# Two transformer layers on one core: splitting x before it is squared, and splitting two weight units earlier

## The chip, the core and the metric

The kernel runs on one core of a Trainium2 chip. Its time is the device time in microseconds (us) of one execution. A core has TensorE (PE, the matrix engine, with PEld for its weight loads), VectorE (DVE), ScalarE (ACT), GpSimd (POOL) and SyncE (SP), which run side by side and wait for each other on semaphores. Transfers from and to memory are issued from the queues of SP, ACT and POOL.

## The reference

Two layers, 512 positions, model width 1024. In each layer x is normed, projected by `w_in` into queries, keys and values of three attention branches, compressed latent inputs of a second attention, and gates; two attentions follow, a merge, an output projection with a residual, and a squared-ReLU MLP of width 4096 with a residual. A last norm ends it.

```python
def rms_norm(x, g):
    y = xf * lax.rsqrt(jnp.mean(xf * xf, axis=-1, keepdims=True) + EPS)
    return (y * g)
...
for l in range(DEPTH):                       # DEPTH = 2
    xn = rms_norm(x, attn_norm[l])
    (nsa_q, kv_c, kv_s, kv_w, nsa_g, cq, ckv, k_rope_raw, gate_a, gate_b) = split_cols(xn @ w_in[l])
    o_a = nsa_attention(...)                 # compressed, selected and window branches
    o_b = mla_attention(...)
    merged = sigmoid(gate_a) * (o_a @ nsa_w_o[l]) + sigmoid(gate_b) * (o_b @ mla_w_o[l])
    x = x + merged @ w_out[l]
    hn = rms_norm(x, mlp_norm[l])
    x = x + square(relu(hn @ w_up[l])) @ w_down[l]
return rms_norm(x, final_norm)
```

## The kernel before

**Tiles.** x lies transposed: eight rows m of 128 features by 512 positions. Weights come in units of 128x1024 numbers, each loaded as float32 into one of two buffers of `stage`. Each operand is split into a rounded part (hi) and the rest (lo), and a product is three matmuls, hi*hi, hi*lo, lo*hi (lines 1375 to 1377). ACT makes the hi part of a weight unit (line 587), DVE the lo part (line 911) or, for some units, POOL (line 487). A unit has one of two slots in `wsplit`, so its split waits until the unit two before it has been used (`s_wused`), and SP loads the next unit into a buffer when its lo part is done (`s_wlo`).

**The norm.** The rows x times gain go into the projections unscaled (`xg`, hi by ACT on line 594, lo by DVE on line 915), and the factor 1/rms is multiplied into the results afterwards. For it ACT squares a row (line 593), DVE adds up the eight squares (line 922, `s_sqadd`), TensorE sums over features with eight small instructions (`mean_square`, line 1395), ACT takes the root (line 598), DVE inverts it and puts it on a diagonal (lines 928, 931), TensorE spreads it over all partitions (`spread`, line 1400), and ACT copies it to `rs` (line 602).

**The order of a layer.** Each engine has its own program, written out in order, and does nothing out of turn. TensorE's first projections are KC and VC (keys and values of the compressed branch), KS (keys of the selected branch), V0 (first half of the values, line 1426), KW, V1, then the rest of PREFIX. KC is unit 0, VC unit 1, KS unit 2, V0 unit 3. `mean_square` stands behind KC and `spread` after five of the eight row steps of VC. V0 waits for `rs` and for its own unit.

In ACT's program, `rs` is followed by `swap` of KC (the rotation of keys, line 623), which waits for DVE's multiplications with the tables times `rs` (lines 1195, 1196, 961), and only then by the hi part of V0's unit; its lo part is POOL's (line 487). A line of PREFIX makes this order, for u = 1, behind all that u = 0 does:

```python
if u in BN and item != ("GATE", FIRST_GATE - 1):
    split_hi(l, BIG[BN[u] + 2])
```

**Around a layer.** Before the loop over layers ACT issues the loads of x and splits unit 0 whole, and then per row squares and splits x; DVE adds a square and makes the lo part of a row in turns. The last eight projections of a layer (`down`, line 1337 adds them to x) prepare the next layer's rows in the same way, and split the next layer's unit 0. Unit 1 is split at the start of the loop's body (`split_hi(l, 1)`, `split_lo(l, 1)`). After the second layer the same code runs with a padded unit of zeros, and the final norm follows.

Of the kernel before, what the change touches and what calls it, by code (L numbers as in the profile page):

```python
# [9 lines left out]
ALU = mybir.AluOpType  # L10
# [191 lines left out]
def build(nc, units, units_n, params, x_in, tables, cf32, cmasks, gates_dram, out):  # L202
    ctx = ExitStack()
    with ctx:
# [72 lines left out]
        def sems(*names):  # L277
            return [sem(n) for n in names]
# [81 lines left out]
        s_params = sem("s_params")  # L360
        s_x = sems("s_x0", "s_x1", "s_x2", "s_x3")
        s_w = sems("s_w0", "s_w1")
# [54 lines left out]
        def _(sp):  # L417
# [166 lines left out]
        def _(act):  # L584
# [3 lines left out]

            def square(n, m, x_ready, gain):
                act.wait_ge(s_gfree, x_ready)  # L590
                if m >= 3:
                    act.wait_ge(s_sqadd, n * KT + (m - 1))
                act.activation(F[:, m % 2 if m > 0 else 2, :], x[:, m, :], ACT.Square).then_inc(s_sq, 1)
                act.activation(xg[:, 0, m, :], x[:, m, :], ACT.Copy, scale=gain).then_inc(s_xhi, 1)

            def root(n):
# [6 lines left out]

            for i in range(4):
                act.dma_start(x[:, 2 * i:2 * i + 2, :], x_in[:, 2 * i:2 * i + 2, :]).then_inc(s_x[i], 16)
            act.wait_ge(s_eps, 1)
            act.activation(nmx[:, 0:1], eps, ACT.Sqrt)
            split_hi(0, 0)
            act.wait_ge(s_params, 16)
            for m in range(KT):  # L610
                act.wait_ge(s_x[m // 2], 16)
                square(0, m, GFREE0 - KT + (m + 1), par_all[:, PR_ATTN + m:PR_ATTN + m + 1])
            with act.Fori(0, L) as l:
# [285 lines left out]
                for m in range(KT):  # L899
                    if m < KT - 1:  # L900
                        split_hi(l, NU - KT + m + 2)
                    square(l * 2 + 2, m, (l + 1) * NG + (GFREE0 - KT + m + 1), nextgain[:, m:m + 1])
            root(L * 2)

        @block.vector
        def _(dve):
# [9 lines left out]

            def norm_sum(n, m, gain):
                dve.wait_ge(s_sq, n * KT + (m + 1))
                if m > 0:
                    if m > 1:  # L920
                        dve.wait_ge(s_sqadd, n * KT + m)
                    dve.tensor_tensor(F[:, 2, :], F[:, 2, :], F[:, m % 2, :], ALU.add).then_inc(s_sqadd, 2 if m == 1 else 1)
                dve.wait_ge(s_xhi, n * KT + (m + 1))
                rest(xg[:, 1, m, :], x[:, m, :], gain, xg[:, 0, m, :]).then_inc(s_xlo, 1)

            def norm_diagonals(n):
# [9 lines left out]
            dve.wait_ge(s_params, 16)  # L936
            split_lo(0, 0)
            for m in range(KT):
                norm_sum(0, m, par_all[:, PR_ATTN + m:PR_ATTN + m + 1])
            dve.wait_ge(s_const, 48)  # L940
            dve.tensor_copy(constb[:, :, :].rearrange("p c n -> p (c n)"), F[:, 4, 0:3 * P]).then_inc(s_masks, 1)
            with dve.Fori(0, L) as l:
# [238 lines left out]
                chain.restart()  # L1181
                split_lo(l, 1)
                dve.wait_ge(s_xlo, l * 16 + 8)
                dve.tensor_copy(nextgain[:, :], par_all[:, bass.ds(l * NPAR + NPAR, KT)])
                dve.tensor_copy(par[:, 0:PR_QN], par_all[:, bass.ds(l * NPAR, PR_QN)])
                dve.tensor_scalar(par[:, PR_QN:PR_KVN], par_all[:, bass.ds(l * NPAR + PR_QN, 2)], MLA_SCALE, None, ALU.mult)
                dve.tensor_copy(par[:, PR_KVN:NPAR], par_all[:, bass.ds(l * NPAR + PR_KVN, NPAR - PR_KVN)]).then_inc(s_par, 1)
                dve.wait_ge(s_par, l + 1)
                norm_diagonals(l * 2)
                for u, item in enumerate(PREFIX):  # L1190
                    name, i = item
                    if u == 0:
                        split_lo(l, BIG[2])
# [179 lines left out]
        def _(pe):  # L1373
# [29 lines left out]
            with pe.Fori(0, L) as l:  # L1403
                def unit(u):
                    split_done(pe, l, u)
# [151 lines left out]
                def gate_ahead(i):  # L1557

                    project(("GATE", i), (lambda k: compressed_scores(i - 3, k)) if i in (3, 4) else None)

                for item in PREFIX:
                    name, i = item
                    if name == "V":
                        pe.wait_ge(s_rs, l * 2 + 1)
                        values_of(i)
                    elif name == "W1":
                        hidden(i)
                    elif name == "W2K":
                        compressed_keys()
                    elif name == "W2V":  # L1570
                        continue
                    elif name == "GATE":
                        gate_ahead(i)
# [315 lines left out]
```

## Time and profile before

| | before |
|---|---|
| median of 3 runs | 1552.65 us (1551.73 to 1553.31) |
| the profiled execution | 1552.64 us, span 1550.8 us |
| TensorE busy | 1509.0 us, 97% |
| DVE, ACT, POOL busy | 892.3, 721.3, 429.5 us |
| mean granted clock of TensorE | 0.994 |
| first matmul | 9.74 us after the span's start |

Matmuls are pipelined and their ends are modelled, so a row's duration (0.39 us for 512 columns) is longer than the step from one start to the next (0.23 us). A granted clock of 1.00 is 2.4 GHz, 0.50 is 1.2 GHz. What counts for the time is when TensorE starts, where it then stands, and what is left after its last matmul.

### The profile page before, as it was taken

To read this page: it belongs to the slowest core of one execution; us is meant where nothing else is said; L and a number is where in the kernel's file an instruction comes from. 1 tells how busy PE (TensorE), PEld (TensorE's weight loads), DVE (VectorE), ACT (ScalarE), POOL (GpSimd) and SP (SyncE) were. 2 spreads that over 40 slices of the span, in tenths; PEclk is the share of its full clock that TensorE was granted. 3 is DMA by queue.
4 is the path that set the end of the run, shared out by engine and by line. 5 is a ranking of instruction groups with operands and counts; after the bars stand their busy time and mean duration, and the time that the engine had idled before them with its cause. 6 is when DMAs were issued, how large, how long until landed. Compare 5 with 4: busy or idle time off the path is not lost.

```text
span 1550.8 us, 23233 instructions
## 1 busy us (share of the span) xinstructions
PE 1509.0 (97%) x7376; PEld 1259.9 (81%) x7376; DVE 892.3 (58%) x1551; ACT 721.3 (47%) x1312; POOL 429.5 (28%) x444
## 2 busy tenths in 40 slices
PE   6999999999999999999999999999999999999996
PEld 5888888888888888888888788787878888888885
DVE  6765755766654444535556757566675535354455
ACT  6753777874432222222366547777644212222232
POOL 1301666685010100101021036767720101010110
PEclk9999999999999999999999999999999999999998
DMA  5333212125332222323323422122352332322223
GB/s 193 109 125 127 89 68 76 42 89 172 101 95 96 95 95 95 100 93 101 101 72 134 153 79 82 56 69 64 99 171 90 97 102 96 99 95 95 95 95 109
DMA packets 43528, 155.55 MB, mean 100 GB/s; under 512 B 5312, under 2 KB 5312, under 8 KB 43424
## 3 DMA queue, kind: packets, MB, share of 16 engines
q1 hardware_dynamic: 37440, 134.23, 26.1%
q0 software_dynamic: 5408, 17.95, 3.5%
q10 hardware_dynamic: 576, 2.10, 0.4%
q8 instruction: 50, 0.82, 0.2%
q14 instruction: 54, 0.44, 0.1%
HBM read 143.78 MB, written 10.49 MB: 99 GB/s over the span
## 4 chain that ended last, share of the span: by engine, by line
PE 82%; issue 8%; DVE 3%; POOL 3%; ACT 2%; DMA 1%; DVEq 0%; POOLq 0%; ACTq 0%
PE G L1375 13%; PE G L1377 13%; PE G L1376 13%; PE O L1377 8%; PE O L1375 8%; PE O L1376 8%; PE O L1648 3%; PE T L1624 3%; PE S L1599 2%; PE T L1375 2%; PE T L1376 2%; PE T L1377 2%; POOL wsplit L487 1%; PE O L1450 1%; ACT wsplit L587 0%
## 5 line engine op out<-in xcount | busy, mean ns | idle before, releaser
L587 ACT ACTIVATE wsplit<-stage 128x1024 fp32r<-128x1024 f32 x229 | 242.3, 1058 | 610.6 <-PE G L1377 280.7
L911 DVE TENSOR_TENSOR wsplit<-stage,wsplit 128x1024 fp32r<-128x1024 f32 x181 | 262.6, 1451 | 70.8 <-ACT wsplit L587 64.1
L1375 PE MATMUL G<-xg,wsplit 128*128 128x512 f32 x592 | 238.9, 403 | 12.1 <-DVE xg L915 10.6
L580 POOL TENSOR_TENSOR F<-Y 128x512 f32<-128x512 f32 x64 | 68.4, 1069 | 637.3 <-DVE Y L1327 637.3
L1376 PE MATMUL G<-xg,wsplit 128*128 128x512 f32 x592 | 231.8, 392 | 0.0
L1377 PE MATMUL G<-xg,wsplit 128*128 128x512 f32 x592 | 231.8, 392 | 0.0
L487 POOL TENSOR_TENSOR wsplit<-stage,wsplit 128x1024 fp32r<-128x1024 f32 x48 | 116.0, 2417 | 138.3 <-ACT wsplit L587 137.9
L1118 DVE CUSTOM_DVE_ANT_0 F<-S,F 128x512 f32<-128x512 f32 x192 | 93.7, 488 | 101.8 <-PE S L1599 64.4
L1375 PEld LDWEIGHTS G<-xg,wsplit 128*128 128x128 f32 x592 | 111.7, 189 | 36.6 <-DVE xg L915 13.3
L742 ACT ACTIVATE F<-F,nmx 128x512 f32<-128x512 f32 x192 | 107.7, 561 | 64.9 <-DVE nmx L1118 63.0
L1377 PEld LDWEIGHTS G<-xg,wsplit 128*128 128x128 f32 x592 | 111.5, 188 | 24.5
L1376 PEld LDWEIGHTS G<-xg,wsplit 128*128 128x128 f32 x592 | 112.0, 189 | 20.8 <-issue 1.0
L1375 PE MATMUL G<-area,wsplit 128*128 128x512 f32 x320 | 124.7, 390 | 0.1
L1376 PE MATMUL G<-area,wsplit 128*128 128x512 f32 x320 | 124.5, 389 | 0.0
L1375 PE MATMUL O<-area,wsplit 128*128 128x512 f32 x320 | 124.5, 389 | 0.0
L1377 PE MATMUL G<-area,wsplit 128*128 128x512 f32 x320 | 124.5, 389 | 0.0
L1376 PE MATMUL O<-area,wsplit 128*128 128x512 f32 x320 | 124.5, 389 | 0.0
L1377 PE MATMUL O<-area,wsplit 128*128 128x512 f32 x320 | 124.5, 389 | 0.0
L1128 DVE TENSOR_TENSOR area_b<-T,area_b 128x512 fp32r<-128x512 f32 x192 | 92.8, 483 | 25.0 <-ACT area_b L737 22.6
L1375 PE MATMUL O<-xg,wsplit 128*128 128x512 f32 x256 | 99.6, 389 | 0.0
L1376 PE MATMUL O<-xg,wsplit 128*128 128x512 f32 x256 | 99.6, 389 | 0.0
L1377 PE MATMUL O<-xg,wsplit 128*128 128x512 f32 x256 | 99.6, 389 | 0.0
(258 smaller groups left out, 2991.3 us busy)
## 6 DMA issues: line engine op xcount, KB each, us to landing
stage<-units SPq DMA_DIRECT2D x230, 512.0 KB, 3.3
stage_n<-units_n SPq DMA_DIRECT2D x22, 512.0 KB, 3.5
gates<-Y POOLq DMA_DIRECT2D x32, 256.0 KB, 2.7
E<-gates POOLq DMA_DIRECT2D x24, 256.0 KB, 3.6
x<-x_in ACTq DMA_DIRECT2D x4, 512.0 KB, 7.2
F<-gates POOLq DMA_DIRECT2D x8, 256.0 KB, 3.8
out<-F SPq DMA_DIRECT2D x6, 256.0 KB, 2.7
rope<-tables POOLq DMA_DIRECT2D x1, 768.0 KB, 7.2
```

The costliest lines, as they stand in the source:

```text
L487: pool.tensor_tensor(wslot(u)[:, 1, :], staged(u), wslot(u)[:, 0, :], ALU.subtract)\
L580: pool.tensor_tensor(F[:, m % 2, :], Y[:, m % 2, :], Y[:, m % 2, :], ALU.mult)\
L587: act.activation(wslot(u)[:, 0, :], staged(u), ACT.Copy).then_inc(s_whin if u in SN else s_whi, 1)
L742: act.activation(prob(i, w), prob(i, w), ACT.Exp, bias=nmx[:, i % 4:i % 4 + 1], scale=-1.0, accum_out=sums[:, i % 4:i % 4 + 1]).then_inc(s ...
L911: dve.tensor_tensor(wslot(u)[:, 1, :], staged(u), wslot(u)[:, 0, :], ALU.subtract)\
L1118: dve.tensor_tensor_reduce(prob(i, w), score_tile(i), maskrow[:, S - w:S], -1.0, 1e38, ALU.add, ALU.min, nmx[:, i % 4:i % 4 + 1]).then_inc ...
L1128: dve.tensor_tensor(pt_view(slot, 1, qt), tp_view(j % 2, qt), pt_view(slot, 0, qt), ALU.subtract)\
L1375: pe.matmul(dst, a(0), b(0), start=first, stop=False)
L1376: pe.matmul(dst, a(0), b(1), start=False, stop=False)
L1377: return pe.matmul(dst, a(1), b(0), start=False, stop=last)
L1624: ins = pe.transpose(TP[j % 2][:, kt * P:(kt + 1) * P], prob(j, S)[:, kt * P:(kt + 1) * P], ident)
L1648: ins = pe.matmul(dst[:, kt * P:S], v, PT[:, slot, c, kt * S:(kt + 1) * S - kt * P], start=opens and c == 0, stop=closes(j) is not None an ...
```

## The change

In the part before the loop, x's first two rows are loaded one by one from ACT's queue, and SP's queue loads the parameters, unit 0 in two halves, the other six rows, and then (waiting for rows 4 and 5) unit 1; POOL issues the constants after rows 4 and 5 instead of after rows 2 and 3. ACT and DVE split all rows of x first, with unit 0's halves behind rows 0 and 1, then unit 1, and square and add up the rows last. TensorE starts KC when the first half of unit 0 is split (`s_lofirst`) and asks for the second half at its fifth row.

In the loop, unit 1 of the next layer is split at the end of the body instead of at its start, unit 0 in halves by DVE; KS's unit is split before the root; and TensorE has `mean_square` behind VC instead of behind KC, `spread` in KS instead of in VC.

```diff
@@ sync
-            for slot in range(2):
-                if slot == 1:
-                    sp.wait_ge(s_x[2], 16)
-                sp.dma_start(stage[:, slot, :], units[slot]).then_inc(s_w[slot], 16)
+            sp.dma_start(par_all[:, :], params).then_inc(s_params, 16)
+            sp.dma_start(stage[:, 0, 0:512], units[0][:, 0:512]).then_inc(s_wfirst, 16)
+            sp.dma_start(stage[:, 0, 512:1024], units[0][:, 512:1024]).then_inc(s_w[0], 16)
+            for i in range(1, 4):
+                sp.dma_start(x[:, 2 * i:2 * i + 2, :], x_in[:, 2 * i:2 * i + 2, :]).then_inc(s_x[i + 1], 16)
             sp.wait_ge(s_x[3], 16)
+            sp.dma_start(stage[:, 1, :], units[1]).then_inc(s_w[1], 16)
+            sp.wait_ge(s_x[4], 16)
@@ gpsimd
-            pool.dma_start(par_all[:, :], params).then_inc(s_params, 16)
-            pool.wait_ge(s_x[1], 16)
+            pool.wait_ge(s_x[3], 16)
@@ scalar, before the loop
-            split_hi(0, 0)
             act.wait_ge(s_params, 16)
             for m in range(KT):
-                act.wait_ge(s_x[m // 2], 16)
-                square(0, m, GFREE0 - KT + (m + 1), par_all[:, PR_ATTN + m:PR_ATTN + m + 1])
+                act.wait_ge(s_x[m if m < 2 else m // 2 + 1], 16)
+                row_hi(m, par_all[:, PR_ATTN + m:PR_ATTN + m + 1])
+                if m == 0:
+                    act.wait_ge(s_wfirst, 16)
+                    act.activation(wslot(0)[:, 0, 0:512], staged(0)[:, 0:512], ACT.Copy).then_inc(s_hifirst, 1)
...
+            split_hi(0, 1)
+            for m in range(KT):
+                row_square(0, m)
@@ scalar, the loop's start
-                split_hi(l, 1)
+                split_hi(l, BIG[2])
...
-                    if u in BN and item != ("GATE", FIRST_GATE - 1):
+                    if 0 < u and u in BN and item != ("GATE", FIRST_GATE - 1):
                         split_hi(l, BIG[BN[u] + 2])
@@ scalar, the loop's end
+                split_hi(l, NU + 1)
@@ vector, before the loop
-            split_lo(0, 0)
             for m in range(KT):
-                norm_sum(0, m, par_all[:, PR_ATTN + m:PR_ATTN + m + 1])
+                row_lo(0, m, par_all[:, PR_ATTN + m:PR_ATTN + m + 1])
...
+            split_lo(0, 1)
+            for m in range(KT):
+                row_sum(0, m)
@@ vector, the loop's start and end
-                split_lo(l, 1)
...
+                split_lo(l, BIG[2])
...
-                    down(QUARTERS - 1, k, k < KT - 1)
+                    down(QUARTERS - 1, k, k < KT - 2)
+                    if k == KT - 2:
+                        split_rounded(dve, l, NU)
+                        first_lo(NU).then_inc(s_lofirst, 1)
+                        second_lo(NU).then_inc(s_wlo[BN[NU] % 2], 1)
                     norm_sum(l * 2 + 2, k, nextgain[:, k:k + 1])
+                split_lo(l, NU + 1)
@@ tensor
                     elif name == "KC":
-                        project(item, lambda k: pe.wait_ge(s_xlo, l * 16 + (k + 1)))
+                        pe.wait_ge(s_lofirst, l + 1)
+                        free(item)
+                        tile(g_tile(item)[:, :], UNIT[item], xg, rows_in)
+                    elif name == "VC":
+                        project(item)
                         pe.wait_ge(s_init, 2)
                         pe.wait_ge(s_const, 48)
                         mean_square(l * 2)
-                    elif name == "VC":
+                    elif name == "KS":
                         project(item, lambda k: spread(l * 2) if k == 5 else None)
```

TensorE's program at the start of a layer, before. G0 is the tile of KC, G1 of VC, T0 of KS, S1 of the mean square, S0 of the spread factor and then of V0:

```order
L1393 ISA [waits s_const,s_init]
L1395 MATMUL S1<-ones,F 128x1 [waits s_sqadd]
...
L1375 MATMUL G1<-xg,wsplit 128x512 [waits s_gfree]
...
L1400 MATMUL S0<-F,ones 128x512 [waits s_diag]
...
L1375 MATMUL T0<-xg,wsplit 128x512 [waits s_gfree,s_wlo0]
...
L1426 MATMUL S0<-wsplit,xg 128x256 [waits s_wlo1,s_rs]
```

The same place in the changed program:

```order
L1451 REGISTER_ALU [waits s_wlo1]
L1418 MATMUL G1<-xg,wsplit 128x512 [waits s_gfree]
...
L1436 ISA [waits s_const,s_init]
L1438 MATMUL S1<-ones,F 128x1 [waits s_sqadd]
...
L1418 MATMUL T0<-xg,wsplit 128x512 [waits s_gfree,s_wlo0]
...
L1443 MATMUL S0<-F,ones 128x512 [waits s_diag]
...
L1469 MATMUL S0<-wsplit,xg 128x256 [waits s_wlo1,s_rs]
```

The mean square (S1) and the spread (S0) have each moved one projection of 24 matmuls further back; V0 (the last row) still waits for `s_rs` and for its unit.

ACT's program from the root to the hi part of V0's unit, before:

```order
L598 ACTIVATE rc<-S1,small 128x4 [waits s_ms]
...
L587 ACTIVATE wsplit<-stage 128x1024 [waits s_wused]
L602 ACTIVATE rs<-S0 128x512 [waits s_spread]
L618 ISA
L623 ACTIVATE F<-G0 32x512 [waits s_cosd]
...
L301 REGISTER_ALU [waits s_w1]
L587 ACTIVATE wsplit<-stage 128x1024 [waits s_wused]
```

And in the changed program:

```order
L590 ACTIVATE wsplit<-stage 128x1024 [waits s_wused]
...
L607 ACTIVATE rc<-S1,small 128x4 [waits s_ms]
L611 ACTIVATE rs<-S0 128x512 [waits s_spread]
L635 ISA
L640 ACTIVATE F<-G0 32x512 [waits s_cosd]
...
L301 REGISTER_ALU [waits s_w1]
L590 ACTIVATE wsplit<-stage 128x1024 [waits s_wused]
```

KS's unit (the upper split) has moved ahead of the root; the split of V0's unit (the last row) stands where it stood, behind `rs` and the rotation of KC.

DVE's program before layer 0's loop body and at its start, in the changed kernel, from the rows of x to the reciprocal:

```order
L933 SCALAR_TENSOR_TENSOR xg<-x,par_all,xg 128x512 [waits s_xhi] x6
L929 TENSOR_TENSOR wsplit<-stage,wsplit 128x1024 [waits s_whi]
L940 TENSOR_TENSOR F<-F 128x512 [waits s_sq]
L940 TENSOR_TENSOR F<-F 128x512 [waits s_sqadd,s_sq] x6
L980 CAST constb<-F 128x384 [waits s_const]
...
L1225 COPY par<-par_all 128x33
L307 ISA
L929 TENSOR_TENSOR wsplit<-stage,wsplit 128x1024 [waits s_whi]
...
L959 RECIPROCAL rc<-rc 128x4 [waits s_rms]
```

Before, the sums stood between the rows' lo parts; now all seven stand behind unit 1, and KS's unit behind them.

## Rows read from the trace of the kernel before

**Rows 1.** The page, part 1: busy us (share of the span) and instructions of TensorE.
```profile
PE 1509.0 (97%) x7376; PEld 1259.9 (81%) x7376; DVE 892.3 (58%) x1551; ACT 721.3 (47%) x1312; POOL 429.5 (28%) x444
```

**Rows 2.** The waits of TensorE, whole span: us in total, times, longest us.
```profile
PE G L1375 <- DVE xg L915: 10.6, 4, 9.7
PE S L1426 <- POOL wsplit L487: 3.0, 2, 1.5
```

**Rows 3.** The timeline of layer 0's start: start us, us, engine, instruction; [idle before <-releaser].
```profile
18.45 0.35 DVE L941 CAST constb<-F 128x384 bf16<-128x384 f32 x1
18.72 1.22 DVE L911 TENSOR_TENSOR wsplit<-stage,wsplit 128x1024 fp32r<-128x1024 f32 x1
20.07 0.17 DVE L1187 COPY par<-par_all 128x33 f32 x1
20.19 0.48 PE L1375 MATMUL G<-xg,wsplit 128*128 128x512 f32 x1
23.72 1.02 PE L1400 MATMUL S<-F,ones 128*128 128x512 f32 x2
33.76 0.35 PE L1426 MATMUL S<-wsplit,xg 128*128 128x256 f32 x1 [1.49 <-POOL wsplit L487]
```

**Rows 4.** Line 922: duration ns min/median/max, first and last start us.
```profile
L922 DVE TENSOR_TENSOR F<-F x35: 679/684/693, 9.6 to 1537.3; 128x512 f32<-128x512 f32 x35
```

**Rows 5.** The timeline of layer 1's start.
```profile
774.49 0.39 PE L1375 MATMUL G<-xg,wsplit 128*128 128x512 f32 x1
...
779.94 0.95 PE L1395 MATMUL S<-ones,F 128*128 128x1 f32 x8
...
781.36 0.49 PE L1375 MATMUL G<-xg,wsplit 128*128 128x512 f32 x1 [0.48 <-DVE wsplit L911]
...
784.88 1.02 PE L1400 MATMUL S<-F,ones 128*128 128x512 f32 x2
...
787.82 0.39 PE L1375 MATMUL T<-xg,wsplit 128*128 128x512 f32 x1
...
788.69 2.40 ACT L623 ACTIVATE F<-G 32x512 f32<-32x512 f32 x4 [2.16 <-DVE F L961]
...
791.11 1.06 ACT L587 ACTIVATE wsplit<-stage 128x1024 fp32r<-128x1024 f32 x1
...
792.25 2.51 POOL L487 TENSOR_TENSOR wsplit<-stage,wsplit 128x1024 fp32r<-128x1024 f32 x1 [59.18 <-ACT wsplit L587]
...
794.91 0.35 PE L1426 MATMUL S<-wsplit,xg 128*128 128x256 f32 x1 [1.49 <-POOL wsplit L487]
```

**Rows 6.** Loads into `stage`: the second unit's, then all of the first 40 us.
```profile
L428 SPq DMA_DIRECT2D stage<-units x1: 344/344/344, 9.3 to 9.3; - x1
...
DMA to landing us min/median/max: 5.1/5.1/5.1
...
DMA to landing us min/median/max: 3.1/4.0/7.7
```

**Rows 7.** Stretches with busy us (x instructions) per engine, granted clock (PEclk), DMA.
```profile
88.00:92.00 4.00, 4.00 (x22) 3.61 (x22) 0.88 (x2) 2.98 (x7) 0.00 (x0) 0.65 0.00 1
92.00:96.00 4.00, 4.00 (x18) 3.30 (x17) 3.72 (x6) 0.85 (x1) 0.00 (x0) 0.92 0.02 7
```

**Rows 8.** The timeline of TensorE around that stretch.
```profile
86.16 2.73 PE L1517 MATMUL T<-ones,csq 128*128 128x1 f32 x24
...
90.24 0.63 PE L1375 MATMUL T<-xg,wsplit 128*128 128x512 f32 x1
90.67 0.63 PE L1376 MATMUL T<-xg,wsplit 128*128 128x512 f32 x1
```

**Rows 9.** The timeline of the end of layer 1.
```profile
1537.18 0.70 ACT L594 ACTIVATE xg<-x,nextgain 128x512 fp32r<-128x512 f32 x1
...
1539.14 0.26 ACT L598 ACTIVATE rc<-S,small 128x4 f32<-128x4 f32 x1 [1.26 <-PE S L1395]
1539.44 0.18 DVE L1350 RECIPROCAL rc<-rc 128x4 f32<-128x4 f32 x1 [0.77 <-ACT rc L598]
```

More of the change, by code:

```diff
@@ L360, in build @@
         s_params = sem("s_params")
-        s_x = sems("s_x0", "s_x1", "s_x2", "s_x3")
+        s_x = sems("s_x0", "s_x1", "s_x23", "s_x45", "s_x67")
+        s_wfirst, s_hifirst, s_lofirst = sems("s_wfirst", "s_hifirst", "s_lofirst")
         s_w = sems("s_w0", "s_w1")
@@ L587, in split_hi, with row_square @@
                 act.activation(wslot(u)[:, 0, :], staged(u), ACT.Copy).then_inc(s_whin if u in SN else s_whi, 1)
-            def square(n, m, x_ready, gain):
-                act.wait_ge(s_gfree, x_ready)
+            def row_square(n, m):
                 if m >= 3:
@@ L593, in square, with row_hi @@
                 act.activation(F[:, m % 2 if m > 0 else 2, :], x[:, m, :], ACT.Square).then_inc(s_sq, 1)
+            def row_hi(m, gain):
                 act.activation(xg[:, 0, m, :], x[:, m, :], ACT.Copy, scale=gain).then_inc(s_xhi, 1)
+            def square(n, m, x_ready, gain):
+                act.wait_ge(s_gfree, x_ready)
+                row_square(n, m)
+                row_hi(m, gain)
             def root(n):
@@ L602, in spread @@
                 act.activation(rs[:, :], SB[0][:, :], ACT.Copy).then_inc(s_rs, 1)
-            for i in range(4):
-                act.dma_start(x[:, 2 * i:2 * i + 2, :], x_in[:, 2 * i:2 * i + 2, :]).then_inc(s_x[i], 16)
+            for i in range(2):
+                act.dma_start(x[:, i, :], x_in[:, i, :]).then_inc(s_x[i], 16)
             act.wait_ge(s_eps, 1)
             act.activation(nmx[:, 0:1], eps, ACT.Sqrt)
-            split_hi(0, 0)
             act.wait_ge(s_params, 16)
             for m in range(KT):
-                act.wait_ge(s_x[m // 2], 16)
-                square(0, m, GFREE0 - KT + (m + 1), par_all[:, PR_ATTN + m:PR_ATTN + m + 1])
+                act.wait_ge(s_x[m if m < 2 else m // 2 + 1], 16)
[3 more added lines that the diff above has]
+                    act.activation(wslot(0)[:, 0, 0:512], staged(0)[:, 0:512], ACT.Copy).then_inc(s_hifirst, 1)
+                if m == 1:
+                    act.wait_ge(s_w[0], 16)
+                    act.activation(wslot(0)[:, 0, 512:1024], staged(0)[:, 512:1024], ACT.Copy).then_inc(s_whi, 1)
+            split_hi(0, 1)
+            for m in range(KT):
+                row_square(0, m)
             with act.Fori(0, L) as l:
@@ L915, in rest, with row_sum @@
                 return dve.scalar_tensor_tensor(out_ap, full, scale, hi, ALU.mult, ALU.subtract)
-            def norm_sum(n, m, gain):
+            def row_sum(n, m):
                 dve.wait_ge(s_sq, n * KT + (m + 1))
@@ L922, in norm_sum, with row_lo, first_lo, second_lo @@
                     dve.tensor_tensor(F[:, 2, :], F[:, 2, :], F[:, m % 2, :], ALU.add).then_inc(s_sqadd, 2 if m == 1 else 1)
+            def row_lo(n, m, gain):
                 dve.wait_ge(s_xhi, n * KT + (m + 1))
                 rest(xg[:, 1, m, :], x[:, m, :], gain, xg[:, 0, m, :]).then_inc(s_xlo, 1)
+            def norm_sum(n, m, gain):
+                row_sum(n, m)
+                row_lo(n, m, gain)
+            def first_lo(u):
+                return dve.tensor_tensor(wslot(u)[:, 1, 0:512], staged(u)[:, 0:512], wslot(u)[:, 0, 0:512], ALU.subtract)
+            def second_lo(u):
+                return dve.tensor_tensor(wslot(u)[:, 1, 512:1024], staged(u)[:, 512:1024], wslot(u)[:, 0, 512:1024],
+                                         ALU.subtract)
             def norm_diagonals(n):
@@ L936, in _ @@
             dve.wait_ge(s_params, 16)
-            split_lo(0, 0)
             for m in range(KT):
-                norm_sum(0, m, par_all[:, PR_ATTN + m:PR_ATTN + m + 1])
+                row_lo(0, m, par_all[:, PR_ATTN + m:PR_ATTN + m + 1])
+                if m == 0:
+                    dve.wait_ge(s_hifirst, 1)
+                    first_lo(0).then_inc(s_lofirst, 1)
+                if m == 1:
+                    split_rounded(dve, 0, 0)
+                    second_lo(0).then_inc(s_wlo[0], 1)
+            split_lo(0, 1)
+            for m in range(KT):
+                row_sum(0, m)
             dve.wait_ge(s_const, 48)
@@ L1192, in _ @@
                     if u == 0:
-                        split_lo(l, BIG[2])
                         dve.wait_ge(s_rs, l * 2 + 1)
@@ L1559, in gate_ahead, with rows_in @@
                     project(("GATE", i), (lambda k: compressed_scores(i - 3, k)) if i in (3, 4) else None)
+                def rows_in(k):
+                    if k == 4:
+                        unit(UNIT["KC", 0])
+                    pe.wait_ge(s_xlo, l * 16 + (k + 1))
                 for item in PREFIX:
```

## The prediction

> **What bounds the kernel now.** I read the page first: TensorE is busy for 97% of the span [rows 1], so the time is TensorE's work plus the places where it stands. The waits of TensorE say where those are near the change [rows 2]: 10.6 us on the lo parts of x's rows, of which 9.7 are the start of the program, and 3.0 us in two waits, one in each layer, of the first matmul of V0 (line 1426) for POOL's lo part of its weight unit. The timelines of the two layer starts then show what these waits hang on [rows 3, 5]. In layer 1 KC runs from 774.49 to 779.94, that is 24 matmuls in 5.45 us, 0.227 us a step. Then come mean_square, VC from 781.36, the spread at 784.88, KS from 787.82, and V0 at 794.91 after a wait of 1.49 us [rows 5].
>
> What the reader is to see is the chain behind that wait. From the spread on TensorE, ACT's copy to `rs`, DVE's three multiplications, ACT's rotation of KC (788.69, 2.40 us), ACT's hi part of V0's unit (791.11, 1.06 us) and POOL's lo part (792.25, 2.51 us) follow one another with almost no gap, and V0 starts 10.03 us after the spread [rows 5]. In layer 0 the same distance is 33.76 - 23.72 = 10.04 us [rows 3]. So V0's start is the spread's start plus 10.0 us, whatever TensorE does meanwhile. Before, TensorE had three row steps of VC and all of KS to do in that time, 8.5 us. The stretches with the granted clock and TensorE's own rows come last [rows 7, 8].
>
> **The change part by part.** The sum is made against the profiled execution, 1552.64 us (span 1550.8 us and 1.84 us around it); the median of the runs is 1552.65 us, the same.
>
> *Layer 1's start.* Splitting unit 1 at the end of the body takes away the 0.48 us for which VC waited at 781.36 [rows 5]. KC's start does not move, since it follows the last `down` without a gap. VC now follows KC at 779.94 and ends 5.45 us later, at 785.39. mean_square costs TensorE 781.36 - 0.48 - 779.94 = 0.94 us, so KS starts at 786.33. Its unit is split by then: ACT can begin its hi part when KC is done, and 1.06 + 1.22 us [rows 5, 3] after 779.94 is 782.2. The root, reciprocal and diagonal have the five row steps of KS to hide in, as they had those of VC. The spread comes 784.88 - 781.36 = 3.52 us after KS's start, at 789.85, and V0 10.03 us after that, at 799.88 instead of 794.91: **+5.0 us**. TensorE has only the last three row steps of KS to fill the 10.03 us with, which took 787.82 - 784.88 = 2.94 us with the spread when VC had them, and stands for 7.1 us. The work of VC before the spread is not lost, but it was cover for the chain, and the cover is gone. The units split earlier gain nothing against this, since V0's split is still behind `rs` and the rotation in ACT's program.
>
> *Layer 0's start.* TensorE starts KC earlier, but again the spread decides, and it is bound by DVE: eight lo parts of rows, two halves, unit 1, seven sums, a cast, four copies, and then KS's unit. The first price that the trace does not show is the landing of unit 1. SP issues it when rows 4 and 5 have landed; the same amount was ahead of the second unit's load before, issued at 9.3 us [rows 6]. It then took 5.1 us, with POOL's constants under way; now these are issued after it. The loads of the first 40 us took 3.1 to 7.7 us [rows 6]. I take 4.1, half way between the shortest and the same load before: 13.4 us. ACT's hi part (1.06) ends at 14.5, DVE's lo part (1.22) at 15.7. Seven sums of 0.68 us [rows 4] make 4.8, to 20.5; the cast 0.35 and four copies of 0.17 [rows 3] make 1.0, to 21.5; KS's lo part 1.22, to 22.7. TensorE is there before: VC from 15.7, 5.45 and 0.94 us, to 22.1. So KS starts at 22.7, the spread at 26.2 and V0 10.04 us later, at 36.3 instead of 33.76: **+2.5 us**, although VC starts at 15.7 instead of 20.19 [rows 3]. The bounds: with 3.1 us for the load it is +1.5, and +0.8 if each of DVE's steps starts some 0.08 us before the end of the one before, as the split at 18.72 does behind the cast of 18.45; with 7.7 us it is +6.1. A gain would need the load to land less than 1.6 us after its issue, which no load here comes near.
>
> *The clock after the wait.* No row shows TensorE standing for 7 us and then at dense work. The 1.49 us before V0 left the clock as it was. But behind 24 one-column matmuls (86.16, 2.73 us) the next matmuls step by 0.43 us instead of 0.227 [rows 8], and the granted clock is 0.65 over one stretch of 4 us and 0.92 over the next [rows 7]: 4 x 0.35 x 2 + 4 x 0.08 x 2 = 3.4 us at 1.2 GHz. That costs 3.4 x (1 - 0.227/0.43) = 1.6 us. The bounds are nothing (as after 1.49 us) and 1.7 us (half of 3.4) in each layer. A wait of 7 us with no matmul at all is nearer to the sparse stretch than to the short wait: **+1.6 us in each layer**. The Trainium skill ("TensorE: Matmul & The Clock Gate", Part 1: The HAM clock gate) says that half rate is the state to which an idle TensorE returns and that activity lifts it; by that rule the sum below stands, and by the short wait alone it would be 3.2 us less.
>
> *The end.* The loop's last pass also splits a padded unit. ACT's hi part goes from 1537.88 (1537.18 + 0.70) to 1538.94, before the root of 1539.14 [rows 9], so it costs nothing there. DVE's lo part goes from 1538.94 to 1540.16, and the reciprocal of 1539.44 is queued behind it, with the diagonal, the last spread and all output behind that: **+0.7 us**. If the root came earlier, ACT's part would cost up to 1.06 us as well.
>
> *Edits at nothing.* The parameters, halves and rows that SP now issues (some 0.35 us each [rows 6]) stand ahead of unit 1, but unit 1 waits for rows 4 and 5 anyway; uncovered, six of them are 2.1 us. The halves of unit 0 make one lo part into two, perhaps 0.1 us of DVE, hidden behind `down`'s matmuls and, in layer 0, ahead of the load of unit 1. The constants that POOL issues later are needed by the mean square at 21.2, about 10 us after their issue; uncovered, they push the spread by as much as they are late. Everything behind V0 keeps its distance to V0, because the chain, the later splits and TensorE's waits are tied to V0 or to `rs`.
>
> Sum: 2.5 + 1.6 + 5.0 + 1.6 + 0.7 = 11.4 us; 1552.64 + 11.4 = **1564.0 us**.
>
> **The rivals.**
> - *The clock stays at 2.4 GHz over the waits.* For it speaks that 1.49 us did nothing; against it the stretch at 88 us. 11.4 - 3.2 = 8.2, 1560.8 us.
> - *Unit 1 lands late.* Its load meets the constants and the narrow units, and takes 7.7 us as the slowest of the first 40 us did [rows 6]: 3.6 us more, 1567.6 us.
> - *Faster: V0's unit is split in time.* If the split did not wait for the rotation, the earlier start would count. KS would end one projection with a spread (787.82 - 781.36 = 6.46 us) after its start, at 29.2 in layer 0 and 792.8 in layer 1, and V0 would gain 4.6 and 2.1 us; with 0.7 at the end the time is 1546.6 us. It decides from the point where the hi part ends 2.5 us before KS does. Against it stands ACT's program, which has that split behind `rs` and the rotation.
> - *The waits are given back.* V0 is late, but ACT and DVE gain room behind it, and TensorE's later waits shrink. For it speaks that TensorE's 3% of idle time have other places; against it that 9.7 us of them are the start and that what follows V0 is tied to it. It would have to give back some 9 us: about 1555 us.
>
> **How the numbers follow.** The forecast gets 0.70, with a range of its own from 1561.5 to 1566.5; the clock that stays 0.11, the late load 0.10, the faster case 0.05, the giving back 0.04. A measurement of this kernel can tell about 0.2%, 3.1 us, from no change. So faster has 0.05, the same 0.04 and slower 0.91. The range from 1559.0 to 1568.0 takes in the clock's and the load's bounds (0.8 + 5.0 + 0.7 = 6.5 us with no clock loss, 1559.1; the late load on top of the forecast, 1567.6) and leaves out the faster case and the giving back.
>
> **What would show it.** In the profile after, TensorE's first matmul is well before 9.74 us, and VC starts near 15.7. The waits of TensorE show V0's first matmul (now line 1469) waiting for POOL for about 7 us in each layer, and V0 starts about 36.3 us after the span's start and 10.0 us after each spread. The granted clock falls to 0.50 behind these waits. KS follows mean_square in layer 1 without a wait. At the end the reciprocal stands behind a split of DVE. I am wrong if V0 starts within 9 us of the spread, if KS in layer 0 starts before 20 us, or if TensorE's total wait for POOL's split stays near 3 us.

## The result, and the profile after

The changed kernel takes **1565.35 us** (median; 1562.69 to 1568.88 in six runs) beside 1552.6 us (1551.54 to 1553.31) before: ratio 1.0085, 95% interval 1.0074 to 1.0095, so 13 us slower. The profiled execution is the shortest of the six, 1562.69 us with a span of 1560.9 us, 10.1 us more than the span before. The tallies of this profile below go by these 10.1 us; experiment 8 has a second profile, at 1565.57 us.

TensorE's busy share hardly tells the two apart (the page's first part, after; [rows 1] before):

```profile
PE 1509.7 (97%) x7376; PEld 1262.6 (81%) x7376; DVE 895.5 (57%) x1555; ACT 723.1 (46%) x1314; POOL 428.8 (27%) x443
```

Its waits do (after, whole span: us in total, times, longest; [rows 2] before):

```profile
PE S L1469 <- POOL wsplit L490: 13.8, 2, 6.9
PE G L1418 <- DVE wsplit L951: 7.3, 1, 7.3
...
PE T L1418 <- DVE wsplit L929: 1.6, 1, 1.6
```

V0's first matmul (line 1469) now waits 6.9 us in each layer where it waited 1.5. The first matmul of all waits 7.3 us instead of 9.7, which is the change's gain, and KS waits 1.6 us once. The timeline of layer 0 after ([rows 3] before) shows how the one becomes the other; columns as in the rows of before:

```profile
7.26 0.79 PE L1418 MATMUL G<-xg,wsplit 128*128 128x512 f32 x1 [7.26 <-DVE wsplit L951]
...
12.69 1.06 ACT L590 ACTIVATE wsplit<-stage 128x1024 fp32r<-128x1024 f32 x1 [0.71 <-DMA stage<-units]
...
15.14 0.49 PE L1418 MATMUL G<-xg,wsplit 128*128 128x512 f32 x1
...
20.30 0.35 DVE L980 CAST constb<-F 128x384 bf16<-128x384 f32 x1
...
20.73 0.95 PE L1438 MATMUL S<-ones,F 128*128 128x1 f32 x8
...
23.25 0.50 PE L1418 MATMUL T<-xg,wsplit 128*128 128x512 f32 x1 [1.58 <-DVE wsplit L929]
...
26.80 1.02 PE L1443 MATMUL S<-F,ones 128*128 128x512 f32 x2
...
33.03 1.06 ACT L590 ACTIVATE wsplit<-stage 128x1024 fp32r<-128x1024 f32 x1
...
34.16 2.49 POOL L490 TENSOR_TENSOR wsplit<-stage,wsplit 128x1024 fp32r<-128x1024 f32 x1 [22.71 <-ACT wsplit L590]
...
36.80 0.55 PE L1469 MATMUL S<-wsplit,xg 128*128 128x256 f32 x1 [6.88 <-POOL wsplit L490]
```

VC starts at 15.14 instead of 20.19, but the spread comes at 26.80 instead of 23.72, and V0 exactly 10.00 us behind it. Layer 1 ([rows 5] before):

```profile
778.53 0.49 PE L1418 MATMUL G<-xg,wsplit 128*128 128x512 f32 x1
...
784.08 0.39 PE L1418 MATMUL G<-xg,wsplit 128*128 128x512 f32 x1
...
789.52 0.95 PE L1438 MATMUL S<-ones,F 128*128 128x1 f32 x8
790.33 0.49 PE L1418 MATMUL T<-xg,wsplit 128*128 128x512 f32 x1
...
793.88 1.02 PE L1443 MATMUL S<-F,ones 128*128 128x512 f32 x2
...
803.88 0.55 PE L1469 MATMUL S<-wsplit,xg 128*128 128x256 f32 x1 [6.89 <-POOL wsplit L490]
```

VC follows KC and KS follows the mean square with no wait, and still V0 stands 25.35 us behind KC's start instead of 20.42: the spread moved one projection later and V0 with it. The clock behind the two waits (after; us, busy us and instructions of PE, PEld, DVE, ACT, POOL, then granted clock, DMA share, GB/s):

```profile
32.00:36.00 4.00, 0.00 (x0) 0.00 (x0) 1.98 (x3) 3.54 (x6) 1.83 (x1) 0.50 0.01 2
36.00:40.00 4.00, 3.20 (x15) 3.23 (x16) 2.90 (x5) 3.03 (x4) 0.65 (x1) 0.50 0.43 131
40.00:44.00 4.00, 4.00 (x27) 4.00 (x27) 3.26 (x4) 2.46 (x5) 0.00 (x0) 0.72 0.40 135
...
800.00:804.00 4.00, 0.12 (x1) 0.15 (x1) 1.99 (x3) 3.53 (x6) 2.50 (x1) 0.50 0.01 2
804.00:808.00 4.00, 4.00 (x23) 4.00 (x24) 3.82 (x6) 3.01 (x5) 0.00 (x0) 0.64 0.46 135
...
92.00:96.00 4.00, 4.00 (x32) 3.83 (x33) 1.49 (x2) 2.44 (x6) 0.00 (x0) 1.00 0.28 114
96.00:100.00 4.00, 4.00 (x19) 3.32 (x18) 2.81 (x5) 2.02 (x3) 0.00 (x0) 1.00 0.00 0
```

TensorE stands, the granted clock goes to 0.50, that is 1.2 GHz, and V0's first matmuls run at that level. The last two rows are the place of the 24 one-column matmuls, which start at 91.37 us here and at 86.16 before [rows 8]: the granted clock fell to 0.65 and 0.92 there before [rows 7] and is at 1.00 now. Where the 10.1 us are, in order of the program (V0 lasts from its first matmul to the first one of KW in TensorE's timeline):

| Stretch | Worked out | us |
|---|---|---|
| layer 0 up to V0 | 36.80 - 33.76 | +3.04 |
| V0 in layer 0 | 45.02 - 36.80 = 8.22 beside 5.82 | +2.40 |
| from there to KC of layer 1 | (778.53 - 774.49) - 5.44 | -1.40 |
| layer 1 up to V0 | 25.35 - 20.42 | +4.93 |
| V0 in layer 1 | 811.01 - 803.88 = 7.13 beside 5.82 | +1.31 |
| from there to the last update of x | (1545.71 - 1535.85) - 10.28 | -0.42 |
| the end | 10.10 - 9.86 | +0.24 |

### The profile page after: what moved, and what is told of

Same layout as the page of the kernel before. It is cut to its first block, busy times and chain, and to the rows that moved or that the text cites. A ratio compares the mean times of both kernels' runs of the same rounds, so it can differ in the third digit from the quotient of the medians.

```text
span 1560.9 us, 23233 instructions
## 1 busy us (share of the span) xinstructions
PE 1509.7 (97%) x7376; PEld 1262.6 (81%) x7376; DVE 895.5 (57%) x1555; ACT 723.1 (46%) x1314; POOL 428.8 (27%) x443
## 4 chain that ended last, share of the span: by engine, by line
PE 82%; issue 9%; POOL 3%; DVE 3%; ACT 2%; DMA 1%; POOLq 0%; SPq 0%; DVEq 0%; ACTq 0%
PE G L1418 13%; PE G L1420 13%; PE G L1419 13%; PE O L1420 8%; PE O L1419 8%; PE O L1418 8%; PE O L1700 3%; PE T L1676 3%; PE S L1651 2%; PE T L1418 2%; PE T L1420 2%; PE T L1419 2%; POOL wsplit L490 2%; PE O L1493 1%; DMA rope<-tables 1%
```

## The experiments

The theory to test: V0's start is the spread's start plus 10.0 us, so the place of the spread is what costs, and the wait that it opens costs once more through the clock. The rivals: the early loads and splits cost, V0's split is merely late in ACT's queue, or the spare unit at the end matters.

**1. The kernel before, with only the order of TensorE changed** (in outline).

```diff
 KC:  project(item, ...)
-     mean_square(l * 2)
-VC:  project(item, lambda k: spread(l * 2) if k == 5 else None)
+VC:  project(item)
+     mean_square(l * 2)
+KS:  project(item, lambda k: spread(l * 2) if k == 5 else None)
```

> The kernel before with one part of the change alone: mean_square behind VC instead of behind KC, and the spread in KS instead of in VC; loads, splits and squares stay as before. Theory (V0 hangs on the spread by a chain of 10.0 us): V0 starts 10.0 us after the spread in both layers, at about 40.0 us in layer 0 (6.2 us later than before) and 801.3 less the shift in layer 1 (6.4 us later); TensorE waits for V0's unit about 7 us twice, and the clock falls behind both: 12.6 us and some 3 us for the clock, about 1568 us. Rival (the cost is in the loads and splits at the start of a layer, not in the place of the spread): no change, 1552.6 us. Rival (ACT and DVE give the wait back later): below 1560 us.

It took 1576.38 us (1575.3 to 1578.04), ratio 1.0159 (1.0145 to 1.0173): slower than the changed kernel. Its waits of TensorE:

```profile
PE S L1426 <- POOL wsplit L487: 13.8, 2, 6.9
...
PE T L1375 <- DVE wsplit L911: 5.1, 2, 2.6
```

V0's waits are those of the changed kernel to the tenth, at 43.87 and 818.25 us and 10.0 us behind spreads at 33.86 and 808.25. So this part alone makes them. The size was missed by 8 us, because a second wait was not foreseen: KS waits 2.6 us in each layer for its own split, which in the kernel before stands behind the root and the diagonals, and the granted clock falls behind this wait too (0.69 from 28 to 32 us, 0.57 from 804 to 808). The changed kernel splits KS's unit ahead of the root, and in that way spares itself this.

**2. The changed kernel, with TensorE in the order of before** (experiment 1's edit, reversed, on the changed kernel).

> The changed kernel with TensorE's order of before: mean_square behind KC, the spread in VC; all else as changed. Theory (chain): in layer 1 V0's wait falls back to about 1.5 us and V0 starts some 0.5 us earlier relative to the layer's start than in the kernel before. In layer 0 TensorE now stands behind KC until DVE's seven sums are done, about 5.6 us, and VC starts at half clock; V0 starts 1 to 3 us later than before. Sum 1553.5 to 1556 us. Rival (loads and splits cost): stays near 1565 us.

1555.65 us (1554.93 to 1556.52), ratio 1.0024 (1.0015 to 1.0033). Some 9 of the 13 us are gone; 3.7 are left beside the kernel before, which took 1551.93 us next to these runs. What is left is in layer 0 (its timeline of TensorE):

```profile
20.78 1.86 PE L1438 MATMUL S<-ones,F 128*128 128x1 f32 x8 [6.08 <-DVE F L940]
...
38.70 0.36 PE L1469 MATMUL S<-wsplit,xg 128*128 128x256 f32 x1 [1.52 <-POOL wsplit L490]
```

V0 waits 1.5 us again, but the mean square waits 6.08 us for the sums of the rows, which are made last now, and the matmuls behind it run at 1.2 GHz (granted clock 0.50 from 20 to 28 us). V0 comes 4.9 us later than before; I had expected 1 to 3. So the rows' new order and the spread's new place belong together: the one has a price in layer 0 that the other hides, and the other costs more.

**3. The clock: 24 unused matmuls ahead of V0's wait.**

```diff
 if name == "V":
+    if i == 0:
+        for n in range(24):
+            pe.matmul(O[n % 2][:, :], xg[:, 0, n % KT, 0:P], xg[:, 0, n % KT, :], start=True, stop=True)
     pe.wait_ge(s_rs, l * 2 + 1)
```

> The changed kernel with 24 matmuls of 128x512 more on TensorE ahead of V0's wait in each layer; their results are not used. Theory (V0 waits 6.9 us and then runs at half clock): V0 starts where it did, but takes 5.8 us instead of 8.2 and 7.1 us; 3 to 4 us less than the changed kernel, about 1560 to 1561.5 us, and the spread of its runs (6 us in the changed kernel) becomes smaller if that too is the clock. Rival (the clock costs nothing in the end, ACT and DVE set the time behind V0): 1565 us.

1560.70 us (1559.88 to 1561.39), ratio 1.0057 (1.0043 to 1.007). The same stretches as above:

```profile
36.00:40.00 4.00, 2.52 (x15) 1.93 (x14) 1.91 (x5) 3.54 (x6) 2.51 (x1) 1.00 0.01 2
...
800.00:804.00 4.00, 2.52 (x12) 1.81 (x11) 1.99 (x3) 3.54 (x6) 2.51 (x1) 1.00 0.01 2
```

V0's waits fall to 1.48 us, since TensorE is given something to do. V0 starts no earlier than in the changed kernel (39.17 instead of 36.80, and 803.91 instead of 803.88), but at 2.4 GHz: it takes 5.83 us in both layers where it took 8.22 and 7.13. The median is 4.65 us lower, 4.0 when each is taken against the kernel before that ran beside it. That is about what the clock costs behind the two waits. It is not a clean price: layer 0's V0 is 2.4 us later here, because KS waits 2.51 us and then runs at a lower clock (0.59 from 24 to 28 us), and in layer 1 the clock stays at 1.00 at the one-column matmuls, where it falls in the changed kernel's profile. The runs now lie within 1.5 us of each other, where the changed kernel's lie within 6.2.

**4. The faster rival: V0's hi part ahead of the copy to `rs`.**

```diff
-                    if 0 < u and u in BN and item != ("GATE", FIRST_GATE - 1):
+                    if 1 < u and u in BN and item != ("GATE", FIRST_GATE - 1):
                         split_hi(l, BIG[BN[u] + 2])
                     if u == 0:
+                        split_hi(l, BIG[3])
                         spread(l * 2)
```

> The changed kernel with the hi part of V0's unit ahead of the copy to rs in ACT's program, so that V0's unit is split long before KS ends. The prediction's faster rival (only that split stands in the way of the earlier start): 1546.6 us. Second theory (ACT's and DVE's work behind rs is itself the chain, and rs is late): the wait moves from V0 to KW, whose unit is split behind the rotation too; KW starts some 1 us later than before in layer 0 and 3 us later in layer 1, and the clock may fall there: about 1556 to 1559 us.

1563.18 us (1561.25 to 1567.05), ratio 1.0079 (1.0065 to 1.0093). V0 starts without a wait, 18.26 us behind KC in layer 1 instead of the 20.42 of before, which is the gain that the rival had there; in layer 0 it is 1.9 us earlier than before, not 4.6. Almost nothing comes of it, since the next projections wait in its place:

```profile
PE T L1419 <- DVE wsplit L930: 12.2, 3, 5.1
```

Two of the three are KW, 5.1 us each. The clock falls behind these waits as it did behind V0's (0.50 from 44 to 48 us and from 808 to 812). The third is KS, 1.95 us in layer 0, and there too the clock falls (0.65 from 24 to 28 us). I had put the result at 1556 to 1559, with KW 1 us later than before in layer 0; it is 3.3 us later (42.88 instead of 39.58). So the wait moved to KW as expected, 1.8 us shorter in each layer, but the time gains little by it. The splits behind `rs` are one chain, and taking its first link out leaves the next late.

**5. The same in the kernel before** (V0's hi part right behind the copy to `rs`, ahead of the rotation).

> The kernel before, with V0's hi part on ACT moved ahead of the rotation of KC (right behind the copy to rs). The theory of the chain: V0's two waits of 1.5 us go, but the rotation and all that follows it on ACT come 1.06 us later, and Q0 waits for that chain, so 1551 to 1553 us. The rival, that V0's wait is all that the chain costs, expects 3 us less, 1549 us.

1553.41 us (1552.67 to 1555.75), ratio 1.0012 (1.0002 to 1.0021). V0's two waits of 1.5 us are gone, and a later projection waits instead, in each layer (layer 0; 0.48 us there before):

```profile
51.64 0.49 PE L1376 MATMUL G<-xg,wsplit 128*128 128x512 f32 x1 [2.15 <-DVE wsplit L912]
```

So the 3 us of V0's waits were never 3 us to be had. The expected band ended at 1553, a little low.

**6. The spread one row step earlier in the kernel before** (`k == 4` for `k == 5` in VC).

> The kernel before, with the spread one row step (0.68 us) earlier in VC and nothing else. The theory of the chain: V0's waits fall from 1.5 to about 0.8 us in each layer and everything behind moves with them, so 1.3 to 1.4 us less than before, 1550.7 us, if the diagonals are ready by then in both layers. The rival, that V0's wait is bound by something other than the spread, expects no difference.

1550.93 us beside 1552.22, ratio 0.9994 (0.9985 to 1.0003): the interval holds no change, but the trace shows the step:

```profile
22.72 1.02 PE L1400 MATMUL S<-F,ones 128*128 128x512 f32 x2
...
32.77 0.35 PE L1426 MATMUL S<-wsplit,xg 128*128 128x256 f32 x1 [0.83 <-POOL wsplit L487]
...
793.48 0.36 PE L1426 MATMUL S<-wsplit,xg 128*128 128x256 f32 x1 [0.82 <-POOL wsplit L487]
```

Nothing but the spread moved in the program, and both of V0's waits fell from 1.5 to 0.8 us, by the 0.68 us of one row step; V0 still starts 10.05 us behind the spread in both layers.

**7. The end: the spare unit's lo part on POOL.**

```diff
 vector:  -                split_lo(l, NU + 1)
 gpsimd:  +                split_lo(NU + 1)
```

> The changed kernel, with only the lo part of the spare second unit at the loop's end on POOL instead of DVE. My theory: in the last layer the reciprocal then follows the root directly and starts 0.5 to 0.6 us earlier; at the end of layer 0 POOL's part (2.5 us) is done long before VC needs it. The time falls by 0.2 to 0.6 us, to the same within what the measurement tells. The prediction's term of 0.7 us expects 0.7 us less.

1566.53 us (1562.16 to 1569.58), ratio 1.0091 (1.0075 to 1.0107), no gain, and its trace shows why:

```profile
1551.39 2.34 POOL L490 TENSOR_TENSOR wsplit<-stage,wsplit 128x1024 fp32r<-128x1024 f32 x1 [44.70 <-ACT wsplit L591]
...
1551.92 0.18 DVE L1393 RECIPROCAL rc<-rc 128x4 f32<-128x4 f32 x1 [0.77 <-ACT rc L608]
1552.13 2.22 DVE L1397 TENSOR_TENSOR F<-constf,rc 128x256 f32<-128x256 f32 x2
```

The reciprocal does follow the root directly. But the two diagonals behind it, 0.76 us in the kernel before and in the changed one, take 2.22 us while POOL's subtraction runs, which costs more than the reciprocal gained.

**8. The changed kernel once more.**

> The changed kernel once more, unchanged, for a second profile. The two waits of V0 and the distance of 10.0 us from spread to V0 should be the same to 0.1 us; the time should lie between 1562 and 1569 us, with a granted clock that is lower the longer the run is.

1565.57 us at a granted clock of 0.987 over the span, beside 0.990 for the 1562.69 us of the first profile. V0 waits 6.88 and 6.89 us and starts 10.0 us behind the spreads, as before. What differs is the clock. V0 stays longer at 1.2 GHz and takes 8.49 and 8.44 us, where it took 8.22 and 7.13; and at the one-column matmuls, which start at 91.80 us here, the granted clock falls again (layer 0 of this run):

```profile
36.00:40.00 4.00, 3.04 (x14) 3.08 (x15) 2.74 (x5) 3.03 (x4) 0.81 (x1) 0.50 0.35 131
40.00:44.00 4.00, 4.00 (x24) 4.00 (x23) 3.29 (x4) 2.61 (x5) 0.00 (x0) 0.62 0.42 135
...
92.00:96.00 4.00, 4.00 (x30) 4.00 (x30) 1.91 (x2) 2.27 (x5) 0.00 (x0) 0.78 0.37 131
96.00:100.00 4.00, 4.00 (x17) 3.33 (x17) 2.36 (x3) 2.61 (x4) 0.00 (x0) 0.80 0.00 0
```

So the 1.00 at that place in the first profile is not the change's doing: the same program has the fall in one execution and not in another. From KW of layer 0 to KC of layer 1 this run takes 734.36 us, the first profile 733.51, and the kernel before 734.91.

**9. What the change gains, without its order.** The early loads, halves and splits of the changed kernel; each row split and squared in one go; TensorE's order and the place of KS's split as before; the spare split on POOL (the rows' part in outline).

```diff
 scalar:  row_hi(m, ...)
+         row_square(0, m)
 vector:  row_lo(0, m, ...)
+         row_sum(0, m)
```

> The changed kernel's early loads (halves of the first unit, parameters and rows from SP) and its earlier split of the second unit, but TensorE in the order of before (mean square and spread in VC), each row split and squared in one go, KS's split behind the root again, and the spare split at the loop's end done by POOL. My theory (the time is set by the spread, because V0 follows it by 10.0 us): VC starts some 2.4 us earlier than before in layer 0 and 0.5 us earlier in layer 1, so the spread and V0 do too, V0's two waits stay near 1.5 us, and the time is 1549 to 1550.5 us beside about 1552. The rival, that the early loads and the rows' new order themselves cost something (contention among the loads, DVE's queue), expects 1552 to 1556 us.

1551.70 us, ratio 0.9998 (0.9989 to 1.0007): no difference, where I had expected 1549 to 1550.5 us. V0 came only 0.63 us earlier than before in layer 0, and 1.26 us in layer 1. DVE's timeline has what ate the rest in layer 0:

```profile
20.46 0.36 DVE L978 CAST constb<-F 128x384 bf16<-128x384 f32 x1 [2.00 <-DMA rope<-tables]
```

The cast waits for all of POOL's loads, which the change issues later; the rotation tables land last, and the parameters, the root and the diagonals are queued behind the cast. At the end POOL's subtraction took the 1.2 us that were left and more, as in experiment 7: the last update of x starts 1.18 us earlier than before (1534.67), the last spread 0.28 us later (1540.41 instead of 1540.13).

**10. Those two places mended, and the spread two row steps earlier.**

```diff
-            pool.dma_start(rope[:, :, :], tables).then_inc(s_const, 16)
+            pool.dma_start(rope[:, :, :], tables).then_inc(s_rope, 16)
...
-                dve.wait_ge(s_const, 48)
+                dve.wait_ge(s_const, 32)
...
+                        dve.wait_ge(s_rope, 16)
                         dve.wait_ge(s_rs, l * 2 + 1)
...
-                        project(item, lambda k: spread(l * 2) if k == 5 else None)
+                        project(item, lambda k: spread(l * 2) if k == 3 else None)
```

The first narrow units are also issued from ACT's queue behind its last split instead of from SP's ahead of KS's unit, and the spare split is DVE's.

> The interleaved kernel with the three things that its trace showed as binding taken out: the spread stands two row steps earlier in VC; the diagonals wait only for the constants and the masks and no longer for the rotation tables (768 KB), and the first narrow units are issued by ScalarE behind its last split instead of ahead of KS's unit on SyncE's queue; and the spare split at the end is DVE's again, not POOL's. My theory (V0 follows the spread by 10.0 us): the spread comes at about 20.7 us in layer 0 and 1.3 us earlier in layer 1, V0 waits for under 0.3 us in each layer, the diagonals at the end take 0.76 us again but start some 0.6 us later, and the time is 1547.5 to 1549.5 us, faster than the kernel before by 0.15 to 0.3%. The rival, that a later link of the chain (Q0, KW) takes the gain, expects 1551 to 1552.5 us.

**1547.80 us** (median of nine, 1547.44 to 1551.91), ratio 0.9975 (0.9965 to 0.9985) to the kernel before, run beside it, and 17.5 us under the median of the changed one: faster than both. TensorE's timeline:

```profile
20.40 1.02 PE L1441 MATMUL S<-F,ones 128*128 128x512 f32 x2
...
30.54 0.35 PE L1467 MATMUL S<-wsplit,xg 128*128 128x256 f32 x1 [0.23 <-POOL wsplit L488]
...
778.98 1.13 PE L1441 MATMUL S<-F,ones 128*128 128x512 f32 x2
...
789.22 0.35 PE L1467 MATMUL S<-wsplit,xg 128*128 128x256 f32 x1 [0.23 <-POOL wsplit L488]
```

The spread is 3.32 us earlier than before in layer 0, and V0 3.22; by layer 1 V0 is 5.69 us earlier. About 0.7 us of these 5.69 is not the edit's: the granted clock stays at 1.00 at layer 0's one-column matmuls in this execution. The span is 4.8 us shorter, 1546.0 us. The rival, that a later link would take the gain, is out: moved by its anchor, the whole chain moves. The edits come in one bundle, so the runs do not show what each gives by itself; for the spread alone, experiment 6 does.

## Why the prediction came out as it did

*V0 hangs on the spread.* This step stands. The distance is 10.0 us in both layers of the changed kernel, in both of its profiles and in experiment 1, and 10.0 to 10.2 us in every other run that leaves V0's split behind the rotation. Experiment 6 moves both ends with a single edit, and experiment 4 cuts the tie by moving the split.

*Layer 1, +5.0.* The trace has +4.93. Each start named (VC without a wait, KS behind the mean square, the spread, V0) is there.

*Layer 0, +2.5.* It was +3.04, by errors of both signs, and what bound it in the end was not what the sum had. The load of unit 1 took about 3.3 us (issued at 9.38, ACT's split at 12.69), not the 4.1 that I chose. The seven sums took 0.77 us each instead of the 0.68 of one alone [rows 4], since ACT's squares fill two buffers and wait for the sums: 14.92 to 20.30, where I had 4.8 us. And I had KS's lo part start when DVE comes free. DVE was free at 20.96; it stood 1.01 us for ACT's hi part, which began at 20.89 only. That part waits for the load of KS's unit, issued at 11.82 behind the narrow units and beside the constants (its issue, and its us to landing):

```profile
L420 SPq DMA_DIRECT2D stage<-units x1: 343/343/343, 11.8 to 11.8; - x1
...
DMA to landing us min/median/max: 9.0/9.0/9.0
```

In the second profile, and in the runs with filler matmuls and with POOL's split, whose programs are the same up to this place, the load took 9.2, 9.9 and 10.5 us, and the hi part began at 21.05, 21.64 and 21.98, each time 0.1 us behind the landing; in the kernel before it took 7.7 us. So the spread of layer 0 was not bound by DVE's queue, as the prediction has it, but by this load, which was in no step of mine. KS started at 23.25 and not at 22.7, and V0 at 36.80, 36.95, 39.17 and 37.89 in the four runs: +3.0 to +5.4. That the first profile lies near +2.5 is in part luck.

*The clock, +1.6 in each layer.* The mechanism holds and the sizes were off: +2.40 and +1.31 in this profile, and +2.67 and +2.62 in the second, 3.7 and 5.3 us together where I summed 3.2. The 4.65 us by which the median falls with 24 matmuls in the gap is of the same size. The forecast took the 1.6 us from a stretch with sparse matmuls [rows 7, 8]; here the clock was at 0.50 when V0 began, and how far into V0 it stayed there differs between the two profiles. The prediction says that no row shows dense work behind a long stand, but the start of the kernel before does (its timeline of TensorE):

```profile
10.33 0.63 PE L1376 MATMUL G<-xg,wsplit 128*128 128x512 f32 x1
10.76 0.63 PE L1377 MATMUL G<-xg,wsplit 128*128 128x512 f32 x1
```

Behind the 9.74 us of the start, matmuls step by 0.43 us, as in the sparse stretch's wake [rows 8], instead of 0.23 up to 13.7 us, although the granted clock is given as 1.00 there. Priced as the sparse stretch was, these 4 us make an estimate of 1.9 us, nearer to what V0 lost. The Trainium skill ("TensorE: Matmul & The Clock Gate", Part 1: The HAM clock gate) has an idle TensorE fall to its lower rate and recover by activity; the two stretches at 0.50 agree, and experiment 3 shows the activity half of it. The rival in which the clock stays put 1560.8 us on the kernel; the kernel in which it was made to stay took 1560.70, and that this is so near is partly luck, since its V0 of layer 0 came 2.9 us later than the sum has it.

*A term that I did not have.* The sum has nothing between V0 and the next layer; the table has -1.40. The kernel before loses time at layer 0's one-column matmuls [rows 7], and the first profile does not, but the second does (experiment 8), so this part comes with the execution and not with the change. Between the two profiles it is 0.85 us. Against the kernel before, the matmuls there gain 1.4 us without the fall, and a later one then waits 0.63 us for DVE. The other 0.55 is in both profiles; 0.24 of it is the wait of Q0, the projection behind V1, which fell from 0.48 to 0.24 us. The rest is open.

*The end, +0.7.* The reciprocal stands behind DVE's split, as forecast (timeline, after; [rows 9] before):

```profile
1548.73 1.23 DVE L929 TENSOR_TENSOR wsplit<-stage,wsplit 128x1024 fp32r<-128x1024 f32 x1 [0.20 <-ACT wsplit L590]
1549.01 0.26 ACT L607 ACTIVATE rc<-S,small 128x4 f32<-128x4 f32 x1 [0.31 <-PE S L1438]
1549.88 0.17 DVE L1393 RECIPROCAL rc<-rc 128x4 f32<-128x4 f32 x1
...
1550.56 1.73 PE L1825 MATMUL S<-F,ones 128*128 128x256 f32 x4 [1.59 <-DVE F L1397]
```

It starts 0.58 us later behind the last update of x (4.17 instead of 3.59 us), but the last spread's four matmuls took 1.73 us, at a granted clock of 0.61, where they took 2.08 before, at 0.50, so +0.24 is left. In the second profile they took 2.07 us at 0.50 again, and from the last update of x to the first output the end cost 0.56 us more than before. The delay was sized about right; what it costs is 0.2 to 0.6 us, by the clock of the last spread.

*The rivals.* A V0 whose unit is split in time was given 1546.6 us; experiment 4 is that kernel, and it took 1563.18. The point that the rival missed is in the next link, KW. The wait that is given back did not happen: from V0 of layer 1 to the last update of x only 0.42 us came back. The late load of unit 1 did not happen; it was KS's unit that came late.

So the time, 1564.0 against 1565.35, rests on one step that was exact (layer 1), one that was bound by another thing than I had (layer 0), a clock term that was short, and an end that cost less. In the second profile, which lies at the median, layer 0 and the clock are 0.7 and 2.1 us above the sum, and some 0.9 us between V0 and the last update of x is below it. The mechanism of V0 and its clock is what the runs show; that the totals lie within 1.4 us of each other owes something to errors of both signs.

## What to carry to other kernels

Before work is moved between a producer and the wait that it feeds, find the anchor of the chain behind that wait (here the spread) and measure the distance; starting the projections earlier gains nothing if the anchor is moved behind one more of them, and a later wait in the same chain takes over when one is removed. A wait that grows from 1.5 to 6.9 us costs more than its length, because the matmuls behind it run at half the clock. When an edit is undone to recover a loss, look in the trace at what the other half of the change then waits for: here the order of the sums, and the last of POOL's loads.

## What the runs showed of the hardware

DVE and POOL were not independent. Two 128x256 multiplications of DVE took 0.76 us alone and 2.22 us beside POOL's 128x1024 subtraction; in experiment 9 (the two instructions of that line: duration ns min/median/max, first and last start us) the first began at 1538.48 and lasted until 0.28 us after POOL's end at 1540.08, and the second took 0.41:

```profile
L1394 DVE TENSOR_TENSOR F<-constf,rc x2: 412/1144/1877, 1538.5 to 1540.3; 128x256 f32<-128x256 f32 x2
```

The Trainium skill ("SBUF — State Buffer", Who interferes with whom) states that a DVE instruction with two inputs in SBUF contends with a GpSimd instruction that reads SBUF, and that issue order decides who blocks. These rows agree: DVE's first multiplication came second here, 0.74 us behind POOL's start.

The clock at the 24 one-column matmuls is not fixed by the program: it stays at 1.00 in one profile of the changed kernel and falls to 0.78 and 0.80 in the other.

The changed kernel's time goes with its clock: its six runs lie between 1562.69 and 1568.88 us with the granted clock falling from 0.990 to 0.986 over the span, while those of the kernel with filler matmuls, at 0.995 to 0.996, lie within 1.5 us, and 21 runs of the kernel before, beside experiments 5 and 7 to 9, within 3.4 us. Long waits alone do not make the scatter: five runs of experiment 1, whose waits are longer, lie within 2.8 us at 0.987 to 0.989.
